# A residual added by token halves, weight splits between a norm's row tiles, and a modulation sum moved behind that norm

**Profile.** How to read it: one execution, slowest core, us unless ns; L and a number is a source line. 1 busy time by engine, 2 the same in 40 slices (tenths; PEclk the granted TensorE clock), 3 DMA queues, 4 the chain that set the end, 5 groups by cost and what they waited for, 6 DMA issues and landing times.

```text
span 1921.0 us, 21427 instructions
## 1 busy us (share of the span) xinstructions
PE 1861.7 (97%) x8387; PEld 1491.6 (78%) x8387; DVE 1177.0 (61%) x1311; ACT 836.7 (44%) x1042; POOL 16.7 (1%) x40
## 2 busy tenths in 40 slices
PE   6899999999999999999999997999999999999997
PEld 2468788888887888878887885888888888888885
DVE  5865565665667667556656767775555555555554
ACT  2234554554545445334433445443344334434443
POOL 1000000000000000000000000000000000000000
PEclk9899999999999999999999998999999999999999
DMA  9978599699896887898788785876666666666663
GB/s 387 397 207 248 163 194 245 202 210 231 205 211 216 230 231 236 234 254 275 249 235 238 253 276 169 279 262 192 192 188 185 192 196 187 185 192 193 186 187 122
DMA packets 208223, 428.92 MB, mean 223 GB/s; under 512 B 18045, under 2 KB 34525, under 8 KB 207738
## 3 DMA queue, kind: packets, MB, share of 16 engines
q1 hardware_dynamic: 206728, 423.99, 75.7%
q10 hardware_dynamic: 1138, 3.50, 0.5%
q0 software_dynamic: 256, 0.05, 0.0%
HBM read 425.34 MB, written 2.10 MB: 223 GB/s over the span
## 4 chain that ended last, share of the span: by engine, by line
PE 45%; issue 39%; DMA 10%; DVE 3%; ACT 2%; SPq 0%; POOL 0%; POOLq 0%; ACTq 0%; DVEq 0%
PE ps L1535 39%; DMA raw<-in_w_in 4%; DMA first<-in_w_ada 2%; DMA raw<-in_w_out 2%; DVE wlo L1049 2%; ACT whi L603 1%; DMA raw<-in_w_proj_fox 1%; PE ps L1493 1%; PE ps L1638 1%; DMA raw<-in_w_proj_gla 1%; PE ps L1519 1%; DVE acc L1096 1%; PE ps L1690 0%; SPq L477 0%; PE ps L1458 0%
## 5 line engine op out<-in xcount | busy, mean ns | idle before, releaser
L1049 DVE TENSOR_TENSOR wlo<-raw,whi 128x1024 fp32r<-128x1024 f32 x608 | 742.9, 1224 | 672.3 <-ACT whi L603 669.9
L603 ACT ACTIVATE whi<-raw 128x1024 fp32r<-128x1024 f32 x608 | 643.6, 1060 | 992.3 <-PE ps L1535 593.1
L1535 PE MATMUL ps<-whi,hT 128*128 128x512 f32 x2304 | 742.6, 398 | 6.2 <-DVE wlo L1049 6.1
L1535 PEld LDWEIGHTS ps<-whi,hT 128*128 128x128 f32 x2304 | 437.7, 190 | 112.8 <-issue 11.9
L1535 PE MATMUL ps<-wlo,hT 128*128 128x512 f32 x1152 | 452.8, 393 | 0.0
L1535 PE MATMUL ps<-whi,obT 128*128 128x512 f32 x1280 | 404.3, 394 | 4.5 <-DVE wlo L1049 2.8
L1535 PE MATMUL ps<-whi,oaT 128*128 128x512 f32 x1280 | 398.2, 390 | 0.0
L1535 PEld LDWEIGHTS ps<-whi,obT 128*128 128x128 f32 x1280 | 242.0, 189 | 56.4 <-DVE wlo L1049 3.2
L1535 PEld LDWEIGHTS ps<-whi,oaT 128*128 128x128 f32 x1280 | 240.3, 188 | 49.9 <-issue 0.2
L1535 PEld LDWEIGHTS ps<-wlo,hT 128*128 128x128 f32 x1152 | 219.1, 190 | 45.0 <-issue 1.0
L1535 PE MATMUL ps<-wlo,obT 128*128 128x512 f32 x640 | 250.3, 391 | 0.0
(11 more groups left out here) (211 smaller groups left out, 706.8 us busy)
## 6 DMA issues: line engine op xcount, KB each, us to landing
raw<-in_w_ff SPq DMA_DIRECT2D x256, 512.0 KB, 4.2
raw<-in_w_in SPq DMA_DIRECT2D x224, 512.0 KB, 5.7
raw<-in_w_ada SPq DMA_DIRECT2D x128, 512.0 KB, 5.4
first<-in_w_ada SPq DMA_DIRECT2D x64, 512.0 KB, 14.0
raw<-in_w_in SPq DMA_DIRECT2D x64, 256.0 KB, 5.5
raw<-in_w_proj_fox SPq DMA_DIRECT2D x32, 512.0 KB, 5.0
raw<-in_w_proj_gla SPq DMA_DIRECT2D x32, 512.0 KB, 5.1
raw<-in_w_out SPq DMA_DIRECT2D x32, 512.0 KB, 5.1
```

Of the source, the lines that this page charges most:

```text
L603: nc.scalar.activation(whi[g % WRING][:], raw[POS_G[g] % RING][:], ACT.Copy).then_inc(s_hi, 1)
L1049: V.tensor_tensor(wlo[g % WRING][:], raw[POS_G[g] % RING][:], whi[g % WRING][:].bitcast(F32), ALU.subtract).then_inc(s_lo, 1)
L1535: i = T.matmul(ps[bank(name, t)][:], src[:, kt, hl, tk], w[sl][:, k, :], start=(kt == 0 and n == 0), stop=(kt == KT - 1 and n == 2))
```

**Old kernel.**

- time, median of 3 runs: 1918.57 us (1917.4 to 1922.5)
- the profiled execution: time: 1922.76 us
- its span, first to last instruction: 1921.0 us
- mean granted clock of TensorE: 0.984
- PE busy: 1861.7 us (97% of the span)
- DVE busy: 1177.0 us (61%)
- ACT busy: 836.7 us (44%)
- moved by DMA: 428.92 MB, mean 223 GB/s

**Task.**

```
mod = silu(c) W_ada + b_ada -> shift1, scale1, gate1, shift2, scale2, gate2
h   = RMSNorm(x) * (1 + scale1) + shift1
h W_in -> GLA q, k, v, gate, low-rank decay; FoX q, k, v, forget logits; two branch gates
branch A: gated linear attention, 4 heads, chunks of 64     branch B: forgetting attention, 16 heads
merged = sig(gA) * (o_A W_A) + sig(gB) * (o_B W_B);  x += gate1 * merged W_out
h2 = RMSNorm(x) * (1 + scale2) + shift2;  x += gate2 * relu(h2 W_1)^2 W_2
out = RMSNorm(x)
```

**Patch.** It has four parts.

1. `residual` works by token halves: multiply half 0, add half 0, multiply half 1, add half 1. Each addition now directly follows the multiplication that it waits for.
2. The splits of FF+3, FF+4 and FF+5 are issued inside the second norm's row loop, at k = 4, 9 and 14, on ACT and on DVE; the FF loop leaves them out.
3. The sums of part 6 go from OUT+29 and OUT+31 to FF+6 and FF+8. The pieces of part 7 go to FF+8, FF+10, ..., FF+38, and its sums to FF+40 and FF+42.
4. All steps of `gla_head` from the scores on are one unit later: scores and attention copy 6, mask 7, values and squares 9, norm 10 and 11, transposes 14, splits 14 and 15. Decays, exponentials and the decayed queries and keys stay at 0, 1 and 2.

```diff
-def ride(m, g0, step):
+def ride(m, g0, step, sums=None):
     for k in range(KT):
         ADA_AT[g0 + step * k] = (m, k)
-    g1 = g0 + step * KT
+    g1 = sums or g0 + step * KT
...
-_g = ride(6, _g, 2)
+
+_g = ride(6, _g, 2, G_FF + 6)
 _g = ride(7, _g, 2)
+
+
+NORM2_UNITS = (4, 9, 14)
...
-                if u == 5:
+                if u == 6:
                     gla_attn(h)
-                if u == 8:
+                if u == 9:
                     gla_squares(h)
...
+                if k in NORM2_UNITS:
+                    hi(G_FF + LEAD + NORM2_UNITS.index(k))
...
-                    hi(G_FF + 64 * it + u + LEAD)
+                    if it or u >= len(NORM2_UNITS):
+                        hi(G_FF + 64 * it + u + LEAD)
...
-                if u == 6:
+                if u == 7:
                     gla_mask(h)
-                if u == 9:
+                if u == 10:
                     norm_mean(h * 2 + 2, s_ss, s_gms, HV)
-                if u == 10:
+                if u == 11:
                     gla_out(h)
-                if u in (13, 14):
-                    gla_split(h, u - 13)
+                if u in (14, 15):
+                    gla_split(h, u - 14)
...
-                dve.wait_ge(s_xl, 64)
-                for t in range(TT):
+                    dve.wait_ge(s_xl, 64)
                     dve.wait_ge(s_bk[bank(name, t)], emptied(name))
                     V.tensor_tensor(xl[:, t, cols], xl[:, t, cols], rt[:, t, :], ALU.add).then_inc(s_x2, 1)
...
+                if k in NORM2_UNITS:
+                    lo(G_FF + LEAD + NORM2_UNITS.index(k))
...
-                    lo(g + LEAD)
+                    if it or u >= len(NORM2_UNITS):
+                        lo(g + LEAD)
...
-                if u == 5:
+                if u == 6:
                     gla_scores(h)
-                if u == 8:
+                if u == 9:
                     gla_values(h)
-                if u == 13:
+                if u == 14:
                     gla_turn(h)
```

**Effect.** Run time stayed within half a per cent, down by 0.36%.

The changed kernel takes 1913.33 us (median of 7 runs, 1908.61 to 1915.81) against 1920.94 for the kernel before (7 runs, 1917.4 to 1922.5). The ratio is 0.9964, 95% interval 0.9949 to 0.9979. Repeated later beside other kernels it was 0.9951 (0.9933 to 0.9968). So the measured median stands 0.3 us above the forecast's own range (1909.0 to 1913.0) and well inside the whole one (1908.5 to 1919.5).

A forecast was written before the change was run, and what follows sets the result against it. PE, busy 97% of the span, bounds the kernel, so gains come from its waits, low clock and shorter chains. A 4.0 + B 1.5 + C 1.4 + D 0.7 = 7.6 us off 1918.57 gives 1911.0; range 1908.5 to 1919.5.

The forecast's parts named there:

- B: End of OUT: with sums moved and the residual reordered, the last residual ends earlier; 1.5 us, bounds 0.8 to 2.5.
- A: Head 1's scores: a PE wait of 2.36 us and 1.7 us of lost clock vanish; 4.0 us, bounds 0 to 4.0.
- C: Second norm and first feed-forward units: new cost 3.1 us against 4.5; gain 1.4 us, bounds -0.3 to 2.8.
- The rival without this wait: Head 1's wait ahead of its scores isn't there in the timed runs; 3.6 us remain, 1915.0 us; chance 0.27.
- the start of the residual: End of OUT: the last residual's chain starts at 1177.08 us, behind DVE's split of FF+2, which waits for ACT.
- The cost of the reordering: Every residual: multiplying and adding by token halves costs about 0.23 us more of DVE.
- I cost this move at nothing: Feed-forward: moving part 7's pieces by nine units was counted as neither gain nor loss.
- the old clock loss of 1.7: Behind the wait for FF+3's split: 1.7 us of work lost to a low clock, counted as saved.
- the wait at FF+5: PE waits 1.3 to 1.5 us for this unit's split; counted as 1.4 with no loss of clock.
- Term D: Last residual at the kernel's end: the first addition fits between the two banks; 0.7 us, bounds 0.5 to 0.8.
- The slower rival: FF+8 to FF+38: the buffer ring starves at 235 GB/s and PE loses 15.0 us; 1926.0 us, chance 0.08.
- The rival of a norm part without gain: Second norm: rows are handed over late and the clock falls, so 2.9 us vanish; 1913.9 us, chance 0.15.

The follow-up runs named there:

- part 4 alone: Kernel before, with only the gated heads' steps from the scores on moved one unit later; ratio 0.9973 (0.9962 to 0.9985) to the kernel before.
- all but part 4: Changed kernel with the heads' steps put back at their old units; ratio 0.9987 (0.9977 to 0.9998) to the kernel before.
- part 3 run: Kernel before, with only part 6's sums and part 7's pieces moved into the feed-forward; ratio 0.9998 (0.9986 to 1.0010).
- lighter loads: Kernel before, with five modulation pieces around head 1 loading 64 of 1024 columns; profile only, PE's wait at head 1's scores 1.09 us.

**Why the prediction was right.**

The sum of the four stretches, 7.7 against 7.6, agrees better than its terms do: B is 1.0 above the forecast and A 0.7 below, and C hangs on a clock that didn't fall in every profile. That they cancel is luck.

**Term A**, 4.0 forecast, 3.3 in the pair of profiles, 3.9 with part 4 alone and 3.6 from all but part 4 to the changed kernel. Over all profiles with full loads the stretch took 25.9 to 26.3 us with the steps at the old units and 22.0 to 22.9 with them one unit later. Mechanism and place are as argued: with part 4 the wait and the low clock are both gone. What the prediction left out is the split of GLA+32, the unit that PE now runs ahead of the scores: in the changed kernel PE stood 0.3 us for it, and the stretch took 0.6 more than in the kernels where that split was in time. The rival without this wait was priced at 0.27 on two pairs of run times. That was a poor reason: 25 runs of before spread evenly from 1915.7 to 1924.6, and the wait stood in each profile of a kernel with the old steps.

**Term B**, 1.5 forecast, 2.5 measured, at the upper bound. The part 3 run gives 2.3 of it alone. The mis-sized item is the start of the residual. The prediction kept DVE's split of FF+2 at its old distance; in the changed kernel the load had come early enough for ACT to copy without waiting, the two splits ran back to back, in the rows that answer to the earlier trace rows, and that of FF+2 ended 19.5 us after the start of OUT+26 instead of 20.4. How much of these 0.9 us is due to the change isn't settled: this distance was 19.2 to 21.8 us in the kernels with the old sums and 19.1 to 20.1 with the moved ones. The cost of the reordering was mis-sized the other way, 0.38 instead of 0.23, because a chained addition starts 0.11 and not 0.04 after its multiplication; half of it, 0.18, is on the path from the residual's start to the reduction. The Trainium skill (VectorE: DVE Perf Modes, section The DRAIN you can't avoid) says of eight chained copies that the semaphore costs nothing extra; these rows don't agree for an instruction that waits for the one directly ahead, as the same four took 2.87 us in that order and 2.49 with the waits one instruction further back.

**Term C**, 1.4 forecast, 1.3 measured, and here the agreement covers two steps that failed. First, "I cost this move at nothing", said of part 7's pieces, was wrong: without it part 2 is slower than before, with it this stretch is 3.2 us shorter than without. I worked out the row loop as if the ring were free, which it is only because the pieces have left. Second, the old clock loss of 1.7 was taken as given. It stood behind FF+3's wait in four of five profiles that have this wait, but not in that of part 4 alone. Where it is absent, C is -0.3 in this stretch, since the two sums came in. What was right: the wait at FF+5, 1.3 to 1.5 forecast and 1.76 measured (1.1 to 1.8 in the four profiles with this row loop and both moves), its cause, 2.4 us a pair, and the full clock behind it. The reason given for the full clock, a wait half as long as the old one, isn't shown: behind the 2.31 us ahead of FF+3 it stayed full as well.

**Term D**, 0.7 forecast, 0.57 measured; 0.1 is the longer gap of the chained additions.

**The slower rival** didn't occur. From FF+8 to FF+40 no unit waited, and the lookahead stayed at 4.0 us or more. Its price rested on DMA engines with nothing to spare at 290 GB/s; over 1208 to 1293 they moved 270 GB/s at a share of 0.82, by the same estimate 329 at full share. The rival of a norm part without gain isn't refuted in size: C hangs on the clock, as above.

Left open: the part of head 1's wait that lighter loads don't remove, when the clock falls behind FF+3's wait, and what moves the stretch from MIX+40 to MIX+72 by 4 us between executions.

**What to carry to other kernels.**

Before splitting or prefetching work is pulled into a serial loop, ask which buffers it will need next and who holds them: the same edit lost 0.13% with pieces of another stream in the ring and gained 0.19% without them. Where two engines hand an item to each other inside such a loop, issue the first half one iteration earlier; it took 0.8 us off each of three insertions. And a gap in a chain that waits for another engine (1.31 us here) can take a 1.22 us instruction at no cost to what follows it; the stretch then took 27.9 us, against 28.1 with all three splits in the loop.

**What the runs showed of the hardware that was not expected.**

- Slow DMA recurs in the same place: at head 1, ACT's copy waited for its load 2.86 us in the kernel before and 3.45 in the changed one, and PE's wait there was 2.3 to 2.7 us in five kernels.
- After a wait of PE of much the same length the clock did different things: it fell behind 2.36 us ahead of the scores (0.71 over 5.8 us) and stayed full behind 2.31 us ahead of FF+3.
- The low clock in PE's first FF unit cost nothing in the kernel before. It was 0.50 for the first 4.3 us in its profile and for 5.4 us with part 4 alone, where FF+1 started 0.4 us later after FF+0; but FF+3 started 13.3 us after FF+0 in both, because it waited for its split behind the row loop.
